# Asking for half of the cache pages from a second queue, and dropping unread products, in a sample attention

**Profiler page.** How to read it: one execution, slowest core, us unless ns; L and a number is a source line. 1 busy time by engine, 2 the same in 40 slices (tenths; PEclk the granted TensorE clock), 3 DMA queues, 4 the chain that set the end, 5 groups by cost and what they waited for, 6 DMA issues and landing times.

```text
span 1913.5 us, 28184 instructions
## 1 busy us (share of the span) xinstructions
PE 1779.4 (93%) x11320; PEld 1518.9 (79%) x11320; DVE 1060.0 (55%) x1513; ACT 545.4 (29%) x781; POOL 143.2 (7%) x135
## 2 busy tenths in 40 slices
PE   6999999999769898999999999999999876999998
PEld 6999976776548574468999987999987544999996
DVE  6776623536531664425776636776623734777642
ACT  5443210102101361313343224333211221433321
POOL 1000020000001121101000011110010000000010
PEclk9999998999869898989999999999999788999999
DMA  4445454212234400624677424677433624343432
GB/s 176 153 153 194 143 168 140 82 49 88 103 120 133 149 1 30 216 90 185 234 262 262 154 88 175 237 264 271 151 135 110 261 103 162 130 142 145 175 111 72
DMA packets 50798, 287.80 MB, mean 150 GB/s; under 512 B 8004, under 2 KB 21344, under 8 KB 26624
## 3 DMA queue, kind: packets, MB, share of 16 engines
q1 hardware_dynamic: 41840, 233.90, 33.9%
q0 software_dynamic: 4272, 46.53, 6.7%
q10 hardware_dynamic: 4608, 6.29, 1.0%
HBM read 280.51 MB, written 41.62 MB: 168 GB/s over the span
## 4 chain that ended last, share of the span: by engine, by line
PE 82%; DVE 9%; ACT 3%; DMA 3%; issue 2%; SPq 1%; POOLq 0%; POOL 0%; DVEq 0%; ACTq 0%
PE ps L687 15%; PE ps L689 15%; PE ps L688 15%; PE ps L699 6%; PE ps L1338 6%; PE ps L1387 4%; PE ps L2155 2%; DVE w_lo L678 2%; PE ps L1568 2%; ACT w_hi L672 2%; PE ps L1271 2%; DVE mem L666 1%; PE ps L1696 1%; PE ps L1543 1%; PE ps L885 1%
## 5 line engine op out<-in xcount | busy, mean ns | idle before, releaser
L687 PE MATMUL ps<-x_hi,w_hi 128*128 128x320 f32 x1408 | 439.1, 312 | 29.1 <-DVE w_lo L678 22.3
L688 PE MATMUL ps<-x_lo,w_hi 128*128 128x320 f32 x1408 | 437.4, 311 | 0.0
L689 PE MATMUL ps<-x_hi,w_lo 128*128 128x320 f32 x1408 | 437.2, 311 | 0.0
L678 DVE TENSOR_TENSOR w_lo<-live,w_hi 128x2048 fp32r<-128x2048 f32 (+1 forms) x120 | 300.7, 2506 | 180.7 <-ACT w_hi L672 180.7
L672 ACT ACTIVATE w_hi<-mem 128x2048 fp32r<-128x2048 f32 (+1 forms) x120 | 250.3, 2086 | 259.1 <-DVE mem L666 259.1
L687 PEld LDWEIGHTS ps<-x_hi,w_hi 128*128 128x128 f32 x1408 | 266.2, 189 | 34.4 <-DVE w_lo L678 25.5
L688 PEld LDWEIGHTS ps<-x_lo,w_hi 128*128 128x128 f32 x1408 | 266.4, 189 | 0.0
L689 PEld LDWEIGHTS ps<-x_hi,w_lo 128*128 128x128 f32 x1408 | 266.3, 189 | 0.0
L687 PE MATMUL ps<-act_hi,w_hi 128*128 128x320 f32 x704 | 219.0, 311 | 6.3 <-DVE w_lo L678 6.3
L689 PE MATMUL ps<-act_hi,w_lo 128*128 128x320 f32 x704 | 218.3, 310 | 0.0
L688 PE MATMUL ps<-act_lo,w_hi 128*128 128x320 f32 x704 | 218.2, 310 | 0.0
(11 more groups left out here) (388 smaller groups left out, 2021.8 us busy)
## 6 DMA issues: line engine op xcount, KB each, us to landing
live<-in_w_fi SPq DMA_DIRECT2D x88, 1024.0 KB, 4.8
live<-in_w_fo SPq DMA_DIRECT2D x32, 1408.0 KB, 6.1
mem<-in_dil SPq DMA_DIRECT2D x16, 1152.0 KB, 11.0
out_old_dil<-in_old_dil POOLq DMA_DIRECT2D x8, 2032.0 KB, 9.1
live<-in_w_even SPq DMA_DIRECT2D x12, 1024.0 KB, 4.8
mem<-in_slc SPq DMA_DIRECT2D x48, 192.0 KB, 2.7
live<-in_w_gate SPq DMA_DIRECT2D x8, 1024.0 KB, 4.8
out_old_dil<-in_old_dil POOLq DMA_DIRECT2D x8, 1008.0 KB, 7.5
```

What stands on the lines that cost most here:

```text
L678: nc.vector.tensor_tensor(w_lo[:, slot, 0:w], ring[:, slot, 0:w], w_hi[:, slot, 0:w].bitcast(F32), ALU.subtract).then_inc(w_split.sem, 1)
L687: nc.tensor.matmul(out, wh, hi, start=first_k, stop=False)
L688: nc.tensor.matmul(out, wh, lo, start=False, stop=False)
L689: return nc.tensor.matmul(out, wl, hi, start=False, stop=last_k)
```

**Old kernel.**

| What | us |
| --- | --- |
| median of three runs | 1907.07 |
| the profiled execution's own time | 1915.5 |
| span in its trace | 1913.5 |
| TensorE busy in it | 1779.4 (93%) |
| VectorE busy | 1060.0 (55%) |
| ScalarE busy | 545.4 (29%) |
| GpSimd busy | 143.2 (7%) |
| unread products of 128x512 in the whole program (L1543, 62 records) | 609.7 to 814.8, about 0.59 each |
| page transfers of the sample attention (L1833, 64) | asked for from 639.9 to 812.2; 2.7 from issue to landing (median) |

**Reference program.**

```python
def gather_pages(pool):
    rows = pool[page_table]                       # 8 sequences, 8 pages of 128 positions each
    return rows.reshape(page_table.shape[0], -1, *pool.shape[2:])
...
past = (state_hgrn[ei], gather_pages(cache_nsa_cmp_kv[ei]),
        gather_pages(cache_nsa_slc_kv[ei]), state_nsa_win_kv[ei])
...
o_c, o_s = nsa_cmp_sel(q, q_pos, kc, vc, slc_all[:, :, 0], slc_all[:, :, 1], rel_bias)
o_w = window_attn(q, win_all[:, :, 0], win_all[:, :, 1], q_pos, k_pos_win, rel_bias)
o_n = g[..., 0:1] * o_c + g[..., 1:2] * o_s + g[..., 2:3] * o_w
```

**Patch.** From the fourth sequence on, SyncE asks for the window and for pages 0, 2, 4 and 6, and GpSimd asks for pages 1, 3, 5 and 7, after the bias addition of the sequence before and under the same wait on the outputs of sequence b - 3. These pages count on a semaphore of their own, and TensorE waits for both counts. The unread products ahead of the window scores are gone from every turn.

```diff
         kv_loaded = [sig(f"cache_loaded{s}", 16) for s in range(3)]
+        kv_odd_loaded = [sig(f"odd_pages_loaded{s}", 16) for s in range(3)]
         NKV_LOADS = PAGES + 1
...
-                for k in range(PAGES):
+                for k in range(0, PAGES, 1 if b < 3 else 2):
...
                 if b:
                     pe.wait_ge(sa_rw.sem, b)
-                    pe_unread(2, 2)
-                pe.wait_ge(kv_loaded[b % 3].sem, 16 * NKV_LOADS * (b // 3 + 1))
+                pe.wait_ge(kv_loaded[b % 3].sem, 16 * (NKV_LOADS + b // 3 * (NKV_LOADS - PAGES // 2)))
+                if b >= 3:
+                    pe.wait_ge(kv_odd_loaded[b % 3].sem, 16 * (PAGES // 2) * (b // 3))
...
+                if 3 <= b + 1 < NB:
+                    pool_pages(pool, b + 1)
+
+        def pool_pages(pool, b):
+            buf = kv_buf[b % 3]
+            pool.wait_ge(sa_o.sem, b - 2)
+            for k in range(1, PAGES, 2):
+                c = b * PAGES + k
+                page = pool.value_load(pages[0:1, c:c + 1], min_val=0, max_val=dram["slc"].shape[0] - 1)
+                pool.dma_start(buf[:, SLC * k:SLC * k + SLC], dram["slc"][ds(page, 1), :, :].rearrange("a p n -> (a p) n"))\
+                    .then_inc(kv_odd_loaded[b % 3].sem, 16)
```

**After the run.** Change in run time: -0.5%.

Over twenty runs each the kernel took 1903.14 us (1896.14 to 1915.82) and the kernel before 1914.37 us (1904.49 to 1937.53). The ratio is 0.995, with an interval of 0.9932 to 0.9967: 6 to 13 us of gain, 9.6 us in the middle, so faster. The profiled executions have spans of 1897.2 us and 1913.5 us. Of those 16.3 us, 2.6 us lie ahead of the sequence loop and 3.5 us behind it, in code that the change doesn't touch. So the reading goes by one stretch: from the end of the penalties on VectorE (the last of VectorE's steps that all sequences wait for) to the first product of the output projection. It took 88.5 us before (747.09 to 835.60 us of the span) and 78.3 us after (744.53 to 822.83).

A forecast was written before the change was run, and what follows sets the result against it. TensorE's gapless chain bounds sample attention at 10.59 us a turn; without the unread products the cache load does. Turns gain 10 us, the first turn about 2: 12 of 1907 gives 1895, put at 1896 us, range 1890 to 1906.

The forecast's parts named there:

- its sum: Whole program: 10 us from the turns and about 2 from the first turn, together 12 us of 1907, giving 1895 us.
- 10 us from the turns: Sample attention, first to seventh scores: 65.2 us become six turns of 8.7, 52.2, plus about 3 us of waits.
- 2 us from the first turn: First turn: deleting 3.75 us of products brings only about 2, since the real scores then do the half-clock work.
- about 9.5 us: Cache load on two queues: GpSimd's four pages take 6 us and land some 3 to 4 us later; 13.1 before.
- some 3 us of waits: Six turns up to the seventh scores: about 3 us of waits remain where the load outlasts the 8.7 us turn.
- both terms: GpSimd's part of the load: 1.5 us a page for four pages, then landing some 3 to 4 us later.
- The prediction's other case: Page requests on GpSimd: at 2.5 us a page, only some 3 to 5 us of gain would be left.
- its own rule: Cache load against turn: they alternate at half their sum, as (13.1 + 8.7) / 2 = 10.9 us on one queue.
- The prediction's way to a slower program: TensorE's clock falls to its half level without the products: about 40 us more, 1935 us in the end; slower 0.11.
- that case: Products deleted, loads on one queue: load and turn alternate at 10.9 us, so the deletion alone would gain little.
- Its price for the clock itself: TensorE at the half clock, 3.75 instead of 1.91 us: seven turns of some 7 us grow by about 40 us.

**Why the prediction held, and where it did not.**

The prediction was 1896 us, a gain of 11 us; its sum gave 12. Measured was a ratio of 0.995 (0.9932 to 0.9967), which is 1897.5 us on the 1907.07 us that it started from, and a stretch 10.2 us shorter in the trace.

**The main cause is that the two halves of the change take away two limits that stood side by side.** Before, a turn was bound by TensorE at 10.59 us, 1.91 us of it unread products, and right behind it by the cache load, which lasted 13.1 us on one queue and had 12.5 us to land: a turn and the next products. Without the products it has 8.7 us, and asking for half of the pages on GpSimd's queue brings it to 9 to 10 us. With the products dropped alone the program got slower, 1.0036 of the time before (1.001 to 1.0062), and the stretch 7.4 us longer. With the second queue alone it did not move, 1.0004 (0.9976 to 1.0032), and a turn still took 10.59 us. With both the program took 0.995 of the time (0.9932 to 0.9967), a turn that waits for nothing takes 8.75 us, and the piece from the first turn's outputs to the seventh scores falls from 56.19 to 45.65 us. These 10.5 us are the gain: the first turn lost 1.7 us and the end gained 1.4, which leaves 10.2 us for the stretch.

**The number owes something to luck.** The prediction's sum was 10 us from the turns and 2 us from the first turn. The turns brought 10.5 us. The first turn was missed by 3.7 us, and half of that was made up by the turns and by an end that it did not forecast.

**Right in the total: splitting the requests shortens the load.** The prediction took half of the pages off SyncE to bring a load from 13.1 to about 9.5 us, and forecast some 3 us of waits that would be left. The loads that were waited for lasted 9.05 and 10.05 us, and TensorE waited 0.43 and 1.57 us, 2.0 us in all. The way there was off in both terms and the errors cancelled: GpSimd needed 1.14 us a page and not 1.5, and the last page took 4.46 and 5.47 us to land and not 3 to 4. With two queues at work a page took 4.5 us, with the products as without them, where it took 2.7 on one. The prediction's other case, 2.5 us a page on GpSimd, did not come up; by its own rule, a load of 13.5 us, it would have left next to nothing of the 3 to 5 us that it was given.

**Wrong: the first turn.** The prediction said that dropping its products, 3.75 us, would bring about 2 us, since the real scores would do the half-clock work in their place. The first turn got longer, from 12.84 to 14.55 us. It did not end with TensorE: GpSimd's bias, VectorE's logits and maximum and ScalarE's exponentials come one after the other and ended 6.45 us after the penalties (744.53 to 750.98), so the products had been free. Without them TensorE had only short scores to do, stood idle for 1.1 us, and ran the turn at a mean granted clock of 0.62 (1.00 is the full clock, 0.50 the half level); the page scores took 3.29 us, where they take 1.88 us at the full clock. With the products put back in this turn alone it took 12.75 us again and the stretch 76.85 us, the shortest of the five kernels, in one trace each. That the program gets faster by it is not shown: its one run took 1903.47 us.

**Half right: the clock.** The prediction's way to a slower program was a clock that falls to its half level for lack of the products. In the whole change, up to the seventh scores, that happened in the first turn only: behind it the clock was 1.00 from 760.32 to 804 us, and after the longest wait for a load, 1.57 us, the scores took 1.05 us, as at the full clock. But with the products dropped on one queue it did happen: waits of 3.17 and 3.63 us were followed by turns of 12.65 and 11.74 us at a mean granted clock of 0.66 and 0.71, for work of 8.7 us. The prediction had put that case at 10.9 us a turn, with little gain; the piece up to the seventh scores came to 12.05 us a turn. It had priced the load's wait and not the clock behind it. Its price for the clock itself was low by its own figures: seven turns of 7 us at 3.75 for 1.91 grow by 47 us and not 40. The Trainium skill, in "TensorE: Matmul & The Clock Gate", section "HAM oscillation — how this bites in real kernels", describes this pattern, a wait for a transfer that leaves the products behind it at the slow clock. The trace of the kernel with the products dropped on one queue agrees: page scores of 2.84 us at 782.71, where they take 1.88.

**Not forecast:** the piece behind the seventh scores was 1.4 us shorter (19.48 to 18.10 us). The granted clock accounts for it. In this piece TensorE idles 3.7 us while VectorE works, and what follows up to the projection ran at 0.50 before, in 9.02 us (826.58 to 835.60), and at 0.78 after, in 7.67 us (815.16 to 822.83). With the products kept and the second queue it ran at 0.77, and with the whole change but the products back in the first turn at 0.54, so it follows neither half of the change. What moved the moment at which the clock fell is open. Of the 2.0 us of waits that are left it is open what would end them: no run told the rate of the DMA engines from the order of the requests.

**What to carry to other kernels.**

Where two limits stand within a microsecond or two of each other, as here TensorE's turn and a load of 13.1 us that had 12.5 us to land, price the change of each alone and of both: here the deletion alone lost 7.4 us of the stretch, the second queue alone gained 2.8 us of it, of which 1.6 us came from the clock at its end, and the program's time did not move; both together gained 10.2 us. Filler work on an engine may go only when what it hides has been shortened first, and it may be worth keeping where the engine waits for others anyway: the two products put back in the first turn shortened the stretch by 1.45 us in its one trace. Before dropping it, look for the wait that would take its place, and count the clock that the wait costs. A queue whose requests for small transfers follow one another at 1.1 us each can be relieved by an engine that is idle, at the price of slower landings.

**What the runs showed of the hardware.**

- In the first turn of the kernel after TensorE worked from 744.62 us with one pause of 1.1 us, and its granted clock was 0.50 up to 752.7 us; the page scores at 752.72 still took 3.29 us. With the two unread products put back ahead of that turn they ran at 0.50 in 3.75 us (749.29 to 753.04), the scores and weights behind them at 0.96 (753.04 to 757), and the page scores, 7.7 us after TensorE began, took 1.88 us.
- GpSimd asked for a page, with its number read from SBUF, every 1.14 us, and SyncE every 1.1 us; the request itself took 0.54 us of GpSimd's time.
- With both queues at work the table of stretches shows 273 GB/s over a whole turn, where the kernel before moved 218 GB/s (first the row of before, then that of after), and a page's landing grew from 2.7 us to 4.5 us on both queues:

```profile
759.93:770.52 10.59, 10.59 (x126) 5.37 (x126) 5.34 (x11) 3.37 (x7) 1.90 (x2) 1.00 0.71 218
767.80:776.50 8.70, 8.69 (x121) 4.67 (x121) 4.88 (x11) 3.37 (x7) 4.09 (x5) 1.00 0.78 273
```
